# The order of the loads at the launch and at the opening of the layers

**Profile.** The page is one execution under the profiler, slowest core; times in us unless marked ns, Lnnn a source line. Parts: engine busy times, 40 slices in busy tenths (PEclk is TensorE's granted clock), DMA queues, the critical chain, the costliest instruction groups (busy, mean ns, idle before and its releaser), DMA issues.

```text
span 3130.6 us, 40517 instructions
## 1 busy us (share of the span) xinstructions
PE 2760.2 (88%) x16475; PEld 1783.8 (57%) x16475; DVE 1327.7 (42%) x2724; ACT 662.8 (21%) x1524; POOL 243.9 (8%) x368
## 2 busy tenths in 40 slices
PE   6996888979888988749987989999999879899998
PEld 3544787554333333324454558888844545588887
DVE  3625445471111111143844547754348335432443
ACT  2134222001111111112321433310023213333100
POOL 0000000001111110111210011100012100100000
PEclk9998999989999999969998999999999989999999
DMA  6112543157999998461101025532221010122220
GB/s 223 54 31 82 213 164 110 68 222 277 421 394 407 409 400 358 187 267 55 42 28 54 28 81 205 215 139 81 78 105 43 27 54 28 54 81 81 103 106 27
DMA packets 146382, 469.88 MB, mean 150 GB/s; under 512 B 15341, under 2 KB 28299, under 8 KB 120087
## 3 DMA queue, kind: packets, MB, share of 16 engines
q1 hardware_dynamic: 126383, 416.29, 35.0%
q0 software_dynamic: 18912, 50.36, 4.3%
q10 hardware_dynamic: 904, 0.66, 0.1%
HBM read 460.90 MB, written 26.28 MB: 156 GB/s over the span
## 4 chain that ended last, share of the span: by engine, by line
PE 43%; DVE 8%; ACT 2%; issue 1%; POOL 0%; SPq 0%; DMA 0%; DVEq 0%; ACTq 0%; POOLq 0%
PE ps_l L2570 36%; PE ps_l L3081 2%; DVE pT_notsel_l L3058 1%; DVE small_l L3056 1%; PE ps_l L76 1%; PE ps_l L3283 1%; DVE pT_notsel_l L3048 1%; DVE small_l L3400 0%; PE ps_l L3163 0%; PE ps_l L159 0%; DVE pT_notsel_l L2806 0%; ACT work_l L3144 0%; PE ps_l L3735 0%; DVE x L2808 0%; ACT arena_l L2898 0%
## 5 line engine op out<-in xcount | busy, mean ns | idle before, releaser
L2570 PE MATMUL ps_l<-ring_l,hT_l 128*128 128x512 f32 (+3 forms) x1536 | 592.5, 530 | 25.9 <-ACT arena_l L2898 13.1
L2570 PEld LDWEIGHTS ps_l<-ring_l,hT_l 128*128 128x128 f32 x1536 | 289.2, 198 | 240.4 <-issue 181.2
L2091 PE MATMUL ps_m<-w_m,gatheredT_m 128*64 128x512 f32 (+1 forms) x784 | 292.8, 643 | 52.5 <-issue 49.3
L2570 PE MATMUL ps_l<-hT_l,ring_l 128*128 128x256 f32 (+1 forms) x1088 | 267.4, 397 | 4.2 <-ACT gla_l L2900 1.4
L2570 PEld LDWEIGHTS ps_l<-hT_l,ring_l 128*128 128x128 f32 x1088 | 208.5, 193 | 45.6 <-issue 10.1
L2570 PE MATMUL ps_l<-ring_l,arena_l 128*128 128x256 f32 x1024 | 224.3, 379 | 0.7 <-ACT arena_l L168 0.7
L2570 PEld LDWEIGHTS ps_l<-ring_l,arena_l 128*128 128x128 f32 x1024 | 194.4, 190 | 28.0 <-ACT arena_l L168 1.6
L2091 PEld LDWEIGHTS ps_m<-w_m,gatheredT_m 128*64 128x64 f32 (+1 forms) x784 | 102.5, 163 | 180.5 <-issue 177.1
L2204 DVE TENSOR_TENSOR silu_m<-silu_m,ps_m 128x256 f32<-128x256 f32 x42 | 17.7, 421 | 374.5 <-ACT silu_m L2156 374.5
L369 PE MATMUL ps_a<-arena_a,ring_a 128*128 128x512 f32 (+2 forms) x496 | 169.6, 518 | 0.9 <-DVE arena_a L517 0.9
L2091 PE MATMUL ps_m<-hT_m,gatheredT_m 128*64 128x512 f32 (+1 forms) x272 | 131.8, 641 | 15.8 <-issue 15.5
(11 more groups left out here) (589 smaller groups left out, 4018.0 us busy)
## 6 DMA issues: line engine op xcount, KB each, us to landing
ring_l<-in_mlp_w SPq DMA_DIRECT2D x32, 2048.0 KB, 8.0
w_m<-in_exp_w_gate SPq DMA_DIRECT2D x49, 1024.0 KB, 13.4
w_m<-in_exp_w_up SPq DMA_DIRECT2D x49, 1024.0 KB, 16.3
w_m<-in_exp_w_down SPq DMA_DIRECT2D x49, 1024.0 KB, 13.3
ring_a<-in_mod_w SPq DMA_DIRECT2D x12, 2048.0 KB, 9.0
pT_notsel_l<-in_mod_w POOLq DMA_DIRECT2D x24, 1024.0 KB, 5.7
ring_a<-in_w_mod SPq DMA_DIRECT2D x9, 2048.0 KB, 8.8
hT_m<-in_exp_w_gate SPq DMA_DIRECT2D x17, 1024.0 KB
```

The source lines that it names most:

```text
L2091: mm = pe_.matmul(PS[h * rows:(h + 1) * rows, 2, :], hg[s % 2][:, k, h * rows:(h + 1) * rows], gu_w[w][:, k, :, :], start=k == 0, stop=k = ...
L2570: mm = pe_.matmul(out, lhsT, rhs, start=start, stop=stop, **group)
```

**Starting point.**

| | before |
|---|---|
| median of 3 runs, us | 3133.8 |
| the profiled execution's own time, us | 3132.42 |
| its span in the profile, us | 3130.6 |
| TensorE busy, share of the span | 88% |
| VectorE busy, share of the span | 42% |
| ScalarE busy, share of the span | 21% |
| mean granted TensorE clock | 0.952 |
| mean DMA rate over the span, GB/s | 150 |

**Reference program.**

```python
# first block
sh1, sc1, gt1, sh2, sc2, gt2 = split(silu(c) @ w_mod + b_mod, 6)
qkv, z, ba, cf = split(modulate(rmsnorm(x, g_mix), sh1, sc1) @ w_in)      # the same for ctx with c_ctx
...
# each hybrid layer
shift1, scale1, gate1, shift2, scale2, gate2 = split(silu(c) @ mod_w + mod_b, 6)
h = rms_norm(x, attn_pre_g) * (1.0 + scale1) + shift1
proj = h @ w_in
...
lam = exp(sum(lam_q1 * lam_k1)) - exp(sum(lam_q2 * lam_k2)) + lam_init    # used by one of the attentions
cos, sin = cos(pos * inv), sin(pos * inv)                                 # used by the rotations of queries and keys
```

**Modification.** At the launch only the identity columns of the constants are loaded in front; the rest of the table is issued ahead of the fifth weight tile. The small vectors go to ScalarE's queue. At the opening of the layers the identity comes first, then the nine vectors, then the first weight tile; behind it the five rows, the positions and the angle columns; the masks and the decay table follow the gate rows. VectorE norms two tiles and makes the columns of the vectors before lambda and the angles, ScalarE scales two tiles before its exponential and its sines, and TensorE turns the first tile before the vectors and makes lambda's product after the first products. In the second layer the same steps stay in the old order.

```diff
@@ mixers
         def loads_sp(sp):
-            sp.dma_start(K[:, :], consts).then_inc(ld_const.sem, ld_const.up(16))
+            sp.dma_start(K[:, AK_ID:AK_TRI], consts[:, AK_ID:AK_TRI]).then_inc(ld_ident.sem, ld_ident.up(16))
             sp.dma_start(x3, x_in.rearrange("(t p) d -> p t d", p=P)).then_inc(ld_x.sem, ld_x.up(16))
             sp.dma_start(c3, ctx_in.rearrange("(t p) d -> p t d", p=P)).then_inc(ld_ctx.sem, ld_ctx.up(16))
 
+        def loads_act(act):
             def vec(r, src):
                 n = src.shape[0] // P
-                sp.dma_start(VR[r % P:r % P + n, r // P * P:r // P * P + P], src.rearrange("(r p) -> r p", p=P)).then_inc(ld_vec.sem, ld_vec.up(16))
+                act.dma_start(VR[r % P:r % P + n, r // P * P:r // P * P + P], src.rearrange("(r p) -> r p", p=P)).then_inc(ld_vec.sem, ld_vec.up(16))
...
-
-        def loads_act(act):
             for dst, src in ((NG, norm_g), (LG, cf_ln_g), (LB, cf_ln_b)):
...
         def cond_pe():
-            pe_.wait_ge(ld_const.sem, 16)
+            pe_.wait_ge(ld_ident.sem, 16)
             pe_.wait_ge(ld_vec.sem, 16 * N_VEC)
...
             for n in range(len(tiles)):
+                if n == 4:
+                    sp.dma_start(K[:, AK_TRI:AK_COLS], consts[:, AK_TRI:AK_COLS]).then_inc(ld_const.sem, ld_const.up(16))
@@ layers
         def tensor_front(l):
 
-            vectors_pe(l)
-            if l:
+            if l == 0:
+                pe_.wait_ge(ld_ident.sem, 16)
+                norm1.pe(0)
+                vectors_pe(0)
+                norm1.pe(1)
+            else:
+                vectors_pe(l)
+                lam_pe(l)
                 down_tail_pe(l - 1)
                 pe_.wait_ge(lam_ready.sem, l + 1)
-            norm1.pe(0)
-            if l == 0:
-                pe_.wait_ge(lam_ready.sem, l + 1)
-            norm1.pe(1)
+                norm1.pe(0)
+                norm1.pe(1)
             first_pe(0, 0)
             first_pe(0, 1)
             norm1.pe(2)
+            if l == 0:
+                lam_pe(0)
+                pe_.wait_ge(vec_cols.sem, 1)
+                pe_.wait_ge(lam_ready.sem, 1)
             norm1.pe(3)
...
             if l == 0:
                 for t in range(NT):
                     norm1.squares(t)
+                norm1.low_act(0)
+                norm1.low_act(1)
                 lam_act(0)
                 cond_act()
                 trig_act()
-                norm1.low_act(0)
-                norm1.low_act(1)
...
         def vector_front(l):
             if l == 0:
-                lam_first_dve(0)
-                trig_dve()
-                lam_row_dve(0)
-                for t in range(NT):
-                    norm1.dve(t)
+                norm1.dve(0)
+                norm1.dve(1)
                 vectors_dve(0)
-                cond_dve()
                 norm1.high_dve(0)
                 norm1.high_dve(1)
+                lam_first_dve(0)
+                norm1.dve(2)
+                norm1.dve(3)
+                lam_row_dve(0)
+                trig_dve()
+                cond_dve()
+                lam_dve(0)
...
         def sync_program(sp):
-            sp.dma_start(POS[:, :], positions.rearrange("(t p) -> p t", p=P), allow_slow_non_contiguous=True).then_inc(ld_pos.sem, ld_pos.up(16))
-            sp.dma_start(K[:, :], consts).then_inc(ld_const.sem, ld_const.up(16))
+            sp.dma_start(K[:, K_ID:K_MASK], consts[:, K_ID:K_MASK]).then_inc(ld_ident.sem, ld_ident.up(16))
+            vectors_sp(sp, 0)
             for n in range(len(tiles)):
                 l, r = n // PER, n % PER
                 if n == 1:
-                    vectors_sp(sp, 0)
+                    rows_sp(sp, 0)
+                    sp.dma_start(POS[:, :], positions.rearrange("(t p) -> p t", p=P), allow_slow_non_contiguous=True).then_inc(ld_pos.sem, ld_pos.up(16))
+                    sp.dma_start(K[:, K_INV:K_COLS], consts[:, K_INV:K_COLS]).then_inc(ld_angle.sem, ld_angle.up(16))
                 if n == RING:
                     gate_sp(sp, 0, 0)
+                    sp.dma_start(K[:, K_MASK:K_INV], consts[:, K_MASK:K_INV]).then_inc(ld_const.sem, ld_const.up(16))
```

More of the change, by code:

```diff
@@ L391, in take @@
             return slot(n)
-        ld_const, ld_x, ld_ctx, ld_vec, ld_gate, ld_bc = (sig(n) for n in ("ld_const", "ld_x", "ld_ctx", "ld_vec", "ld_gate", "ld_bc"))
+        ld_ident, ld_const, ld_x, ld_ctx, ld_vec, ld_gate, ld_bc = (sig(n) for n in ("ld_ident", "ld_const", "ld_x", "ld_ctx", "ld_vec", "ld_gate", "ld_bc"))
         stored = sig("stored")
@@ L412, in loads_sp @@
             j0 = CF_TAPS // 2 - (GROWS - 1)
-            sp.dma_start(VR[0:NTAPS * 4, P:2 * P], cf_w[j0:j0 + NTAPS, :].rearrange("j (r p) -> (j r) p", p=P)).then_inc(ld_vec.sem, ld_vec.up(16))
+            act.dma_start(VR[0:NTAPS * 4, P:2 * P], cf_w[j0:j0 + NTAPS, :].rearrange("j (r p) -> (j r) p", p=P)).then_inc(ld_vec.sem, ld_vec.up(16))
             vec(P + CB2, c_2)
-        def loads_act(act):
             for dst, src in ((NG, norm_g), (LG, cf_ln_g), (LB, cf_ln_b)):
@@ L734, in l2_pe @@
         def l2_pe():
+            pe_.wait_ge(ld_const.sem, 16)
             pe_.wait_ge(p_ev.sem, copies(11))
@@ L1211, in delta_dve @@
         def delta_dve():
+            dve_.wait_ge(ld_const.sem, 16)
             dve_.memset(ST[:, :], 0.0).then_inc(s_zero.sem, s_zero.up())
@@ L2574, in product, with rows_sp @@
             return mm
-        ld_const, ld_pos, ld_vec, ld_row, ld_gate = (sig(n) for n in ("ld_const", "ld_pos", "ld_vec", "ld_row", "ld_gate"))
+        ld_ident, ld_angle, ld_const, ld_pos, ld_vec, ld_row, ld_gate = (sig(n) for n in ("ld_ident", "ld_angle", "ld_const", "ld_pos", "ld_vec", "ld_row", "ld_gate"))
         stored = sig("stored")
         N_VEC, N_ROW, N_GATE = 16 * 9, 16 * 5, 16 * 3
+        def rows_sp(sp, l):
+            p = params[l]
+            for n, row in enumerate((p["lq1"], p["lk1"], p["lq2"], p["lk2"])):
+                sp.dma_start(LR[0:1, n * 32:(n + 1) * 32], row.rearrange("(a n) -> a n", a=1)).then_inc(ld_row.sem, ld_row.up(16))
+            sp.dma_start(WA[0:16, :], p["wa2"]).then_inc(ld_row.sem, ld_row.up(16))
         def vectors_sp(sp, l):
@@ L2586, in vectors_sp @@
                 sp.dma_start(VR[r0:r0 + n, :], src.rearrange("(r p) -> r p", p=P)).then_inc(ld_vec.sem, ld_vec.up(16))
-            for n, row in enumerate((p["lq1"], p["lk1"], p["lq2"], p["lk2"])):
-                sp.dma_start(LR[0:1, n * 32:(n + 1) * 32], row.rearrange("(a n) -> a n", a=1)).then_inc(ld_row.sem, ld_row.up(16))
-            sp.dma_start(WA[0:16, :], p["wa2"]).then_inc(ld_row.sem, ld_row.up(16))
         gate_parts = (spare[:, 0:D], spare[:, D:2 * D])
@@ L2612, in layers, with lam_pe @@
         lam_s, lam_e, lam_row, lam_mm, lam_ready = sig("lam_s"), sig("lam_e"), sig("lam_row"), sig("lam_mm"), sig("lam_ready")
+        VEC_BANK, LAM_BANK = (6, 7), (7, DOWN_BANK["2"])
         def vectors_pe(l):
-            if l == 0:
-                pe_.wait_ge(ld_const.sem, 16)
-            else:
+            if l:
                 pe_.wait_ge(down_added.sem, down_added.at(down_at("11", 1)))
             pe_.wait_ge(ld_vec.sem, N_VEC * (l + 1))
-            vec_bank, lam_bank = (2, 3) if l == 0 else (7, DOWN_BANK["2"])
-            pe_.transpose(PS[:, vec_bank, 0:R_ALL], VR[0:R_ALL, :], ident[0:R_ALL, 0:R_ALL]).then_inc(vec_turned.sem, vec_turned.up())
+            pe_.transpose(PS[:, VEC_BANK[l], 0:R_ALL], VR[0:R_ALL, :], ident[0:R_ALL, 0:R_ALL]).then_inc(vec_turned.sem, vec_turned.up())
+        def lam_pe(l):
+            if l == 0:
+                pe_.wait_ge(ld_angle.sem, 16)
             pe_.wait_ge(lam_row.sem, l + 1)
-            pe_.matmul(PS[:, lam_bank, 0:1], ones, lam[0:1, 2:3], start=True, stop=True).then_inc(lam_mm.sem, lam_mm.up())
+            pe_.matmul(PS[:, LAM_BANK[l], 0:1], ones, lam[0:1, 2:3], start=True, stop=True).then_inc(lam_mm.sem, lam_mm.up())
         def lam_first_dve(l):
@@ L2645, in vectors_dve @@
             dve_.wait_ge(vec_turned.sem, l + 1)
-            vec_bank, lam_bank = (2, 3) if l == 0 else (7, DOWN_BANK["2"])
-            dve_.tensor_copy(VC[:, :], PS[:, vec_bank, 0:R_ALL]).then_inc(vec_cols.sem, vec_cols.up())
+            dve_.tensor_copy(VC[:, :], PS[:, VEC_BANK[l], 0:R_ALL]).then_inc(vec_cols.sem, vec_cols.up())
             dve_.wait_ge(vec_cols.sem, l + 1)
@@ L2653, in vectors_dve, with lam_dve @@
             dve_.tensor_scalar(VC[:, R_HN + 6:R_HN + 8], VC[:, R_HN + 6:R_HN + 8], 1.0 - lam_inits[l], None, ALU.mult).then_inc(own_v.sem, own_v.up())
+        def lam_dve(l):
             dve_.wait_ge(lam_mm.sem, l + 1)
-            dve_.tensor_copy(lam[:, 3:4], PS[:, lam_bank, 0:1]).then_inc(lam_ready.sem, lam_ready.up())
+            dve_.tensor_copy(lam[:, 3:4], PS[:, LAM_BANK[l], 0:1]).then_inc(lam_ready.sem, lam_ready.up())
         def cond_act():
@@ L2687, in trig_dve @@
         def trig_dve():
-            dve_.wait_ge(ld_const.sem, 16)
+            dve_.wait_ge(ld_angle.sem, 16)
```

(2 more changed lines are left out.)

**Outcome.** The kernel needs nearly the same time, 0.34% less.

The changed kernel takes 3125.75 us in the median of 11 runs, beside 3134.18 for 11 runs of the kernel before. The medians are 8.4 us apart. The ratio taken over all these runs is 0.9966, with an interval of 0.9954 to 0.9978: on 3134 us it is 10.7 us faster, and between 6.9 and 14.4. The forecast was 14.5 us faster, which lies just outside that interval. The median is 1.75 us above the forecast range of 3114 to 3124; on the 3133.8 us from which the forecast counted, the ratio gives 3123.1, inside the range.

The account below looks back on a forecast made before the run. The prediction took loads to bound TensorE at the launch and the chain from SyncE's first issue to bound the layers' first product: 3133.8 - 2.3 - 12.5 + 0.3 = 3119.3 us, range 3114 to 3124.

Parts of the forecast that it names:

- the opening of the layers: Start of the first layer: the first product starts near 1398 instead of 1410.59, 12.5 us earlier.
- lambda's later product: First layer: the wait for lambda, now later, may cost 0.3 us.
- the ten small issues: SyncE at the layers' start: ten issues at about 0.43 us each put the first weight tile's issue at 1389.8.
- lambda and angles: First layer: both leave the path to the first product and fall under that product.
- the weight tile: First layer's load: 5.41 us of transfer plus an estimated 2 us to start up, landing near 1397.3.
- The rival: Layers' start: nine vector issues at 2.66 us each delay the product to near 1417, giving 3138 us; chance of slower 0.02.
- the launch's term of 2.3 us: Launch: 864 KB of the consts table go behind the modulation tiles, at 5.41 us per 2048 KB, 2.3 us earlier.
- The second queue: Launch: moving the small vectors to another queue removes no bytes and should give little by itself.

**Why the prediction was nearly right in the sum, and wrong in one term.**

**The cause of the gain is the opening of the layers.** From SyncE's first issue there to the first product it took 25.10 us before and 11.83 after, 13.3 less. With the layers' part alone the interval was 11.88 us and the kernel's ratio 0.9961 (0.9941 to 0.9982), all of the gain within its interval. The prediction gave this term 12.5 us and took off 0.3 for lambda's later product. That product, now ahead of the second pair of token tiles, took 0.6 (0.31 and a gap of 0.30), and at that pair 12.7 us are left: 15.0 between the two traces, less the 2.3 by which the kernel after came to the layers earlier. The steps were right too: the ten small issues took 3.9 us, the first weight tile is what the product waits for, and lambda and angles run under the products. Two sizes were off and cancelled, which is luck: the ten issues had been put at 4.3 us, and the weight tile at 7.4 from its issue, where it took 7.87. (The prediction's 1397.3 for its landing should be 1397.2 by its own terms.)

**The rival was weaker than its price.** A slower kernel was to come about if each of the nine vector issues took the 2.66 us of one in the chain. They took 0.25 to 0.42. The trace before could have said so: only the first vector issue behind the constants and the weight tile took 2.66 us there, and the next eight, behind the same transfers, took 0.27 to 0.42.

**Why the two halves don't add.** With the loads alone reordered the product started 23.17 us behind the first issue, with the engines' work alone reordered 17.08: gains of 1.9 and 8.0, and 13.3 with both. Each half leaves the other's wait as the last one.

**The step that failed: the launch's term of 2.3 us.** The prediction worked out how much earlier the last modulation tile lands from the bytes moved behind it, and counted that in full at the end, as if TensorE took the same time for the tile. It landed 1.6 us earlier (38.15 against 39.75), and the projection didn't start earlier at all (49.49 against 49.43). TensorE spent it: in this trace its granted clock was 0.5 from 36 to 42 us, 1.2 GHz, and the tile's 64 products took 3.60 us; in the trace before they had 1.00, 2.4 GHz, and took 1.93. With only the launch part changed it was the same, 3.60 us and a projection start of 50.37. With short filling products that kept TensorE at work between the tiles, the last tile took 1.93 us and the projection started at 48.20. So the loads were worth 1.2 us there, at full clock. The Trainium skill, "TensorE: Matmul & The Clock Gate", Part 1, says that the slow clock is the default state and that activity releases it; the filled launch agrees, with 1.00 where the unfilled one had 0.5. It isn't the new launch in every execution: of four profiles of the old launch without filling three had the last tile at 1.93 us, and one at 3.31 with the projection at 50.57. The 2.3 us of loads were nearly there at the first two modulation tiles, which came 2.25 us earlier (21.39 against 23.64, 26.72 against 28.98); the rest was lost between the second and the third, 6.03 us apart instead of 5.36. Why stays open.

**The second queue seems to have given nothing at the end by itself**, as the prediction had it; no run moved the vectors alone. Their transposition came at 12.71 us instead of 18.97, but the first modulation tile still was what TensorE waited for, and it came 2.25 us earlier, which the 864 KB moved back account for by themselves (2.3 by the prediction's sum). The Trainium skill, "Trainium Kernel Development and Optimization", Key Constraints, says that the queues of several engines share the same DMA engines and that using more of them saves issue time only; the trace agrees, with 353 GB/s after and 351 before from 3 to 21 us, in which the vectors are moved.

**Two things to be wary of.** The changed kernel's profile reaches the layers 2.3 us earlier, which is the launch's forecast to the digit. That is a coincidence: the projection had gained nothing, three kernels with the same code up to the layers as before reached them at 1385.81, 1389.29 and 1393.98 us, the kernel before at 1385.49, and the launch part alone at 1388.50.

The other is the profiled pair's end, 9.2 us apart. Between the same two instructions of the first attention the kernel before needed 54.5 us at a clock of 0.97, the kernel after 58.5 at 0.88, and the kernel with only the launch part changed, the layers' code untouched, 57.8 at 0.91. So these 4.0 us are a lower clock and not a wait for the loads moved back in the layers. Whether they are chance isn't shown: the one other profile without any part of the change (the kernel before with filling products at the launch) took 54.5 us too, and all seven profiles with some part of it took 57.8 to 58.7.

What adds up is 12.7 us at the layers and about nothing at the launch, or 8.7 if the 4.0 us of the attention come with the change in every execution; both lie within the measured 6.9 to 14.4. Whether the launch part makes the whole kernel slower, the same or faster by a microsecond isn't settled: alone its ratio was 0.9984 (0.9961 to 1.0007).

**What to carry to other kernels.**

At an opening, list for the first product what it needs, load that first and in small pieces, and give each engine the work on that path before side work such as angles or scalars; change both, since either alone leaves the other's wait as the last one. A load that lands earlier is worth its time only if the engine that waits for it runs as fast as before: look at the granted clock of the stretch behind it. Price a change by intervals inside a stage, and before calling a later difference of one pair of profiles a loss, look at the same stretch in several profiles whose code there is untouched: here four such profiles, beside the kernel before, took 57.8, 57.8, 57.8 and 54.5 us.

**What the runs showed of the hardware.**

On SyncE's queue the first small issue right behind 3.6 MB of constants and weights took 2.66 us, and the next eight, behind the same transfers, 0.27 to 0.42; behind 64 KB the first one took 0.42. The same code of the first attention took 54.5 or 57.8 us by the clock that TensorE was granted, 0.97 or 0.91; that difference of 3.3 us is more than the 2.3 that the launch part was forecast to bring.
